# Gate and up products of eight middle chunks in three feed-forward layers, with the operands' roles exchanged

### What does this kernel compute?

```python
D_MODEL = 1024; SEQ = 256; D_FF = 2816
def swiglu(h, w_gate, w_up, w_down):
    return (jax.nn.silu(h @ w_gate) * (h @ w_up)) @ w_down

def modulated_sublayer(x, mod, g, b, fn, res_w):
    shift, scale, gate = mod[:, 0, None, :], mod[:, 1, None, :], mod[:, 2, None, :]
    y = fn(x * (1.0 + scale) + shift)
    return layer_norm(DEEPNORM_ALPHA * x + res_w * (1.0 + gate) * y, g, b)
```

### What does the change do?

In the last three FFNs, chunks 1 to 8 (units 2 to 17) are done with both tiles at once. For each of four blocks of 128 weight columns (two of gate, two of up) the block is stationary and all 256 tokens move, so gate lands in one bank and up in the other with inner channels on the partitions. The result needs no transposes and is split from the product in place. Silu, multiply and the two halves of the split are each one instruction of 512 elements per partition in place of two of 256. The down products of chunk c-1 follow the gate and up products of chunk c, for both tiles together. In the last FFN one multiplication of VectorE (`first_gate(0)`) moves from unit 17 to unit 18.

```diff
+                    def up_both(c):
+                        pe.wait_ge(hid_ready, ffn_units[s] + 2 * c)
+                        for b in range(4):
+                            for k in range(KD):
+                                j0 = base[s] + 3 * c + k // 4
+                                if b == 0 and k % 4 == 0:
+                                    slot_wait(j0)
+                                w = slice((k % 4) * 512 + b * P, (k % 4) * 512 + b * P + P)
+                                mm = product(G[b // 2][:, b % 2 * SEQ:(b % 2 + 1) * SEQ], w_hi[:, j0 % RING, w],
+                                             w_lo[:, j0 % RING, w], hT_hi[:, k, :], hT_lo[:, k, :], k == 0, k == KD - 1)
+                                if b == 3 and k == 3:
+                                    mm.then_inc(freed(j0), 1)
+                            if b % 2:
+                                mm.then_inc(gu_done, 1)
...
                     else:
                         up(0)
                         enter_second(s, 1)
-                    for i in range(BACK - 1 if s == 0 else 0, LAST):
+                        up(1)
+                        down(0, frees=second_half(1))
+                        turn(1)
+                        for c in range(1, NCH - 2):
+                            up_both(c)
+                            if c > 1:
+                                down(2 * c - 2, frees=freed(base[s] + 3 * c + 1))
+                            down(2 * c - 1, frees=freed(base[s] + 3 * c + 1) if c == 1 else None)
+                        up(BOTH.stop)
+                        down(BOTH.stop - 2)
+                        down(BOTH.stop - 1)
+                    for i in range(BACK - 1 if s == 0 else BOTH.stop, LAST):
...
+                    def silu_both(c):
+                        act.wait_ge(gu_done, ffn_units[s] + 2 * c + 1)
+                        nc.scalar.activation(sg[:, :, :], G[0][:, :].rearrange("p (q n) -> p q n", q=2), ACT.Silu)\
+                            .then_inc(silu_done, 2)
+                    def take_hi_both(c):
+                        old = base[s] + 3 * c - 1
+                        act.wait_ge(hid_ready, ffn_units[s] + 2 * c + 2)
+                        act.wait_ge(slot_free[old % RING], sum(not free_by_piece(j) for j in range(old % RING, old + 1, RING)))
+                        nc.scalar.activation(fT_hi[:, :, :].rearrange("p t (q n) -> p q t n", q=2),
+                                             hid[:, :, :].rearrange("p q (t n) -> p q t n", t=2), ACT.Copy)\
+                            .then_inc(fT_hi_ready, 2)
...
+                    def hidden_both(c):
+                        dve.wait_ge(silu_done, ffn_units[s] + 2 * c + 2)
+                        dve.wait_ge(gu_done, ffn_units[s] + 2 * c + 2)
+                        dve.wait_ge(fT_ready, ffn_units[s] + 2 * c)
+                        nc.vector.tensor_tensor(hid[:, :, :], sg[:, :, :], G[1][:, :].rearrange("p (q n) -> p q n", q=2),
+                                                ALU.mult).then_inc(hid_ready, 2)
+                    def take_lo_both(c):
+                        dve.wait_ge(hid_ready, ffn_units[s] + 2 * c + 2)
+                        dve.wait_ge(fT_hi_ready, ffn_units[s] + 2 * c + 2)
+                        nc.vector.tensor_tensor(fT_lo[:, :, :].rearrange("p t (q n) -> p q t n", q=2),
+                                                hid[:, :, :].rearrange("p q (t n) -> p q t n", t=2),
+                                                fT_hi[:, :, :].rearrange("p t (q n) -> p q t n", q=2).bitcast(F32),
+                                                ALU.subtract).then_inc(fT_ready, 2)
```

More of the change, by code:

```diff
@@ L296, in build, with in_both, turned_count @@
         LAST = len(UNITS) - 1
+        BOTH = range(2, 2 * NCH - 4)
+        def in_both(s, i):
+            return s > 0 and i in BOTH
+        def turned_count(s, i):
+            if s == 0:
+                return i + 1
+            n = len(UNITS) + (len(UNITS) - len(BOTH)) * (ffn_units[s] // len(UNITS) - 1)
+            return n + i + 1 - (len(BOTH) if i >= BOTH.stop else 0)
         GATED = (base[last_sub] + 3 * NCH - 4, base[last_sub] + 3 * NCH - 1)
@@ L1040, in take_hi @@
                     def take_hi(i):
-                        act.wait_ge(hid_tr, ffn_units[s] + i + 1)
+                        act.wait_ge(hid_tr, turned_count(s, i))
                         nc.scalar.activation(fT_hi[:, i % 2, :], T[i % 2][:, 0:CW], ACT.Copy).then_inc(fT_hi_ready, 1)
@@ L1064, in _ @@
                     for i in range(BACK if s == 0 else 0, LAST + 1):
+                        if in_both(s, i):
+                            if i % 2:
+                                silu_both(i // 2)
+                                take_hi_both(i // 2)
+                            for n in mid_slots(i) + end_slots(i):
+                                split_hi(base[s] + n)
+                            continue
                         if i == 0:
@@ L1883, in hidden @@
                         dve.wait_ge(silu_done, ffn_units[s] + i + 1)
+                        if s > 0 and BOTH.stop <= i < BOTH.stop + 2:
+                            dve.wait_ge(fT_ready, ffn_units[s] + BOTH.stop)
                         if s == 0 and 2 <= i < BACK:
@@ L1921, in _ @@
                             enter_first_half(s)
-                        if i != 1:
+                        if in_both(s, i):
+                            if i % 2:
+                                hidden_both(i // 2)
+                        elif i != 1:
                             hidden(i)
@@ L1927, in _ @@
                             split_lo(base[s] + 31)
-                        if s == last_sub and i == 17:
-                            first_gate(0)
                         if s == last_sub and i == 18:
@@ L1938, in _ @@
                             split_lo(base[s] + 2)
-                        take_lo(i)
+                        if not in_both(s, i):
+                            take_lo(i)
+                        elif i % 2:
+                            take_lo_both(i // 2)
                         for n in mid_slots(i):
@@ L1949, in _ @@
                         if s == last_sub and i == 18:
+                            first_gate(0)
                             first_add(0)
```

### What did one profiled run look like?

One profiled execution on the slowest core, in us unless ns is written; L12 is line 12 of the kernel. 1 busy time (PEld: TensorE's weight loads), 2 busy tenths in 40 slices (PEclk: granted clock), 3 DMA queues, 4 the chain that ended last, 5 costly groups with the idle time before them and its releaser, 6 DMA issues.

```text
span 1015.1 us, 13208 instructions
## 1 busy us (share of the span) xinstructions
PE 996.6 (98%) x5019; PEld 823.0 (81%) x5019; DVE 810.3 (80%) x1234; ACT 507.7 (50%) x757; POOL 51.1 (5%) x101
## 2 busy tenths in 40 slices
PE   8999999999999999999999999999999999999997
PEld 6778888889978788888888888888878778888885
DVE  5989898689898888888779878877887896666485
ACT  3644345376767554343536343443587664434440
POOL 1000000013311000000000000000100000000000
PEclk9999999999999999999999999999999999999999
DMA  9999998548343599979848997974224449656531
GB/s 352 409 365 397 389 381 323 185 172 292 115 155 112 207 352 391 312 279 338 298 142 327 351 325 269 375 284 146 81 71 166 167 164 327 233 209 236 179 125 42
DMA packets 72546, 254.81 MB, mean 251 GB/s; under 512 B 8801, under 2 KB 10337, under 8 KB 72482
## 3 DMA queue, kind: packets, MB, share of 16 engines
q1 hardware_dynamic: 68946, 242.91, 66.0%
q0 software_dynamic: 3104, 10.39, 3.1%
q10 hardware_dynamic: 432, 0.66, 0.2%
HBM read 252.85 MB, written 1.07 MB: 250 GB/s over the span
## 4 chain that ended last, share of the span: by engine, by line
PE 89%; DVE 4%; DMA 2%; ACT 2%; issue 1%; SPq 0%; DVEq 0%; ACTq 0%
PE bank L2028 27%; PE bank L2032 27%; PE bank L2031 27%; PE bank L2471 2%; DMA arena<-in_ada_w_dram 2%; PE bank L2157 1%; PE bank L2179 1%; DMA w_raw<-in_w_dram 1%; PE bank L2168 1%; PE bank L2146 1%; PE bank L2257 1%; PE bank L2287 0%; DVE arena L1284 0%; DVE w_lo L1263 0%; PE bank L2014 0%
## 5 line engine op out<-in xcount | busy, mean ns | idle before, releaser
L1263 DVE TENSOR_TENSOR w_lo<-w_raw,w_hi 128x2048 fp32r<-128x2048 f32 (+2 forms) x165 | 345.6, 2112 | 23.5 <-ACT w_hi L916 23.5
L2028 PE MATMUL bank<-w_hi,hT_hi 128*128 128x512 f32 (+3 forms) x832 | 330.1, 397 | 2.2 <-DVE hT_lo L1319 1.1
L2032 PE MATMUL bank<-w_lo,hT_hi 128*128 128x512 f32 (+3 forms) x832 | 319.3, 384 | 0.0
L2031 PE MATMUL bank<-w_hi,hT_lo 128*128 128x512 f32 (+3 forms) x832 | 318.8, 383 | 0.0
L916 ACT ACTIVATE w_hi<-w_raw 128x2048 fp32r<-128x2048 f32 (+3 forms) x156 | 288.8, 1854 | 40.8 <-DMA w_raw<-in_w_dram 26.3
L2028 PEld LDWEIGHTS bank<-w_hi,hT_hi 128*128 128x128 f32 x832 | 156.3, 188 | 34.9 <-DVE hT_lo L1319 3.9
L2032 PEld LDWEIGHTS bank<-w_lo,hT_hi 128*128 128x128 f32 x832 | 156.3, 188 | 30.9
L2031 PEld LDWEIGHTS bank<-w_hi,hT_lo 128*128 128x128 f32 x832 | 156.8, 188 | 26.9
L1038 ACT ACTIVATE arena<-bank 128x256 f32<-128x256 f32 x88 | 33.6, 382 | 272.5 <-PE bank L2032 272.5
L1284 DVE SCALAR_TENSOR_TENSOR arena<-arena,c_row 128x1024 f32<-128x1024 f32 x131 | 155.8, 1218 | 8.8 <-DMA arena<-in_ada_w_dram 8.7
L2028 PE MATMUL bank<-w_hi,fT_hi 128*128 128x512 f32 x352 | 138.0, 392 | 0.9 <-DVE fT_lo L1891 0.9
(11 more groups left out here) (258 smaller groups left out, 929.6 us busy)
## 6 DMA issues: line engine op xcount, KB each, us to landing
w_raw<-in_w_dram SPq DMA_DIRECT2D x306, 512.0 KB, 5.5
arena<-in_ada_w_dram SPq DMA_DIRECT2D x132, 512.0 KB, 7.5
m_o<-in_ada_w_dram SPq DMA_DIRECT2D x10, 512.0 KB, 7.1
gate_row<-gate_scratch POOLq DMA_DIRECT2D x6, 512.0 KB, 5.1
arena<-in_ln_g_dram POOLq DMA_DIRECT2D x6, 512.0 KB, 4.7
arena<-in_ln_b_dram POOLq DMA_DIRECT2D x6, 512.0 KB, 6.8
w_raw<-in_w_dram SPq DMA_DIRECT2D x8, 256.0 KB, 2.8
w_raw<-in_w_dram SPq DMA_DIRECT2D x8, 192.0 KB, 2.8
```

The source lines that it names most:

```text
L1263: op = nc.vector.tensor_tensor(w_lo[:, j0 % RING, c], raw_of(j0)[:, c], w_hi[:, j0 % RING, c].bitcast(F32), ALU.subtract)
L2028: mm = nc.tensor.matmul(dst, a_hi, b_hi, start=start, stop=False)
L2031: nc.tensor.matmul(dst, a_lo, b_hi, start=False, stop=False)
L2032: return nc.tensor.matmul(dst, a_hi, b_lo, start=False, stop=stop)
```

### How fast was the old version?

| | |
|---|---|
| time, median of 3 runs | 1017.18 us (1016.81 to 1017.81) |
| the profiled execution | 1016.78 us, span 1015.1 us |
| busy share of the span | TensorE matmul 98%, its weight loads 81%, VectorE 80%, ScalarE 50%, GpSimd 5% |
| granted TensorE clock | 0.998 |
| chain that ended last | TensorE 89%, VectorE 4%, DMA 2%, ScalarE 2%, issue 1% |

### What was predicted before the run?

TensorE's stream was taken as the bound: 14.7 us more for narrow matmuls, 11.3 us less for transposes, net 3.4 us slower, with small stalls likely at chunk 1. Forecast 1021.3 us, range 1018.8 to 1025.5.

### Faster or slower?

The edit cost 0.83% of the run time.

The changed kernel takes 1026.12 us (median of 4 executions, 1024.01 to 1026.97) against 1017.11 us before: the ratio is 1.0083, with a 95% interval of 1.007 to 1.0095. It is 9.0 us slower, where 4.1 us were forecast with an upper bound of 8.3 us (1025.5 us).

The account below looks back on a forecast made before the run.

Parts of the forecast that it names:

- The direction: Whole kernel: predicted slower, with chances 0.80 slower, 0.12 same and 0.08 faster.
- the two large terms: TensorE's stream over 24 chunks: twice the instructions add 14.7 us; 48 pairs of transposes dropped save 11.3 us.
- The narrow matmuls: Gate and up products on TensorE: 10.91 us becomes 11.52 us per chunk, 14.7 us more for 24 chunks.
- The transposes that go: TensorE, after the down matmuls: 48 pairs at about 0.235 us each are dropped, 11.3 us less.
- The net of the two: TensorE's stream over 24 chunks: longer matmul streams less the saved transposes leave the kernel 3.4 us slower.
- The tight place at chunk 1: Before chunk 2: VectorE's product ready about 561.6, wanted at 561.9; small stalls likely, up to about a microsecond per FFN.
- ScalarE and VectorE: In the changed chunks: their shorter work brings nothing, as neither ends a wait there.

### Why was the prediction wrong?

The changed kernel took 1026.12 us against 1017.11 us; 1021.3 us had been forecast, with a range up to 1025.5 us. The direction and the two large terms held; a wait was sized too small, and what the clock does after such a wait had no term.

- **The narrow matmuls** (96 of 256 columns for 48 of 512, forecast 14.7 us more). Right. With these matmuls of the kernel before cut in two and nothing else changed, it took 1032.51 us, 15.2 us more. This is the main cause of the outcome: the interval goes from 0.2273 us only to 0.120 us when the columns are halved. At half, 0.114 us, the stream would have cost nothing, by estimate, and the change would have gained.
- **The transposes that go** (48 pairs at 0.235 us, forecast 11.3 us less). Held as far as the runs tell: the changed kernel without its one new wait (taken away by issuing modulation loads later in the second FFN) took 1021.61 us, 10.9 us less than the narrow matmuls alone. The traces agree: a chunk of the narrow matmuls with its two pairs of transposes takes 2 x 8.72 us, and a middle chunk of the changed kernel 16.98 us, 0.46 us less, or 0.23 us a pair. The two kernels differ in the order of the work as well, so this is read from a difference and was not isolated.
- **The net of the two** (forecast 3.4 us). Without that wait the change costs 4.3 us; done only in the third and fourth FFN it cost 3.06 us, 1.5 us for each. A chunk in the middle is 0.15 us longer, 1.2 us per FFN. The rest lies in chunk 1, whose narrow stream takes 11.87 us and not 11.51, with a short wait (0.22 us) for the low part of its second weight slot in it.
- **The tight place at chunk 1** (forecast: only 12 down matmuls stand between chunk 1 and chunk 2, VectorE's product would just be in time, and small stalls of up to about a microsecond per FFN were likely; the forecast time holds about 0.7 us for all three). This step failed. The estimate was worked out from VectorE's order in the third FFN, and there it held: the product was done at 567.64 us, and chunk 2 began at 568.49 without a wait. In the second FFN a load that the estimate did not look at comes later. The code there issues three modulation loads ahead of the load of slot 7, the second of chunk 2's weight slots, and ScalarE can start on that slot only 12.5 us after chunk 1's first matmul (373.08 against 360.55), where in the third FFN it is 8.7 us (562.56 against 553.88). Silu and the product that frees the banks stand behind that slot, so TensorE waits 2.65 us, 2.8 us over its usual interval. With the three loads issued behind that slot and not ahead of it, and four later pieces put off, the slot lands 3.4 us earlier, the wait is gone and the time is 1021.61 us; with the four pieces put off alone the wait stayed. With the loads left late and only silu and the product put ahead of that slot's work, the wait falls to 0.57 us and the time to 1022.48 us. So the late load and the order behind it make the wait together, and either remedy takes most of it away.
- **The clock** (no term). Behind the wait the granted clock of the profiled execution is at half, and chunk 2's stream takes 13.10 us in place of 11.51, 1.6 us. It does not fall behind every such wait: three of the changed kernel's four executions had a mean granted clock of 0.996 over the span, as the profiled one, and took 1026.02 to 1026.97 us; the fourth had 0.998 and took 1024.01 us. With the four later pieces put off and the wait unchanged (2.70 us), one had 0.996 (1026.41 us) and three 0.998 (1024.18 to 1025.14 us). In the profiles without half clock there the mean is 0.998 or 0.999. So by these times the wait alone would have left the kernel inside the range, and the clock, in three executions of four, took it out; what decides whether the clock falls stays open.
- **ScalarE and VectorE** (forecast: their shorter work brings nothing). Held: TensorE's stream is longer although VectorE is busy 4 us less.

Together: 3 x 1.5 us for the stream, 2.8 us for the wait and 1.6 us for the clock are 8.9 us of the 9.0 measured. That fit is closer than the data allow. From the starts of TensorE's rows in the two profiled executions, the second FFN loses 5.7 us, the third 1.3 us and the fourth 1.6 us, and another 0.6 us is there by the end of the first FFN, which the change leaves alone; by the same point the five other kernels are 0.1 to 0.65 us behind.

### What carries over to other kernels?

Before exchanging which operand moves, count the matmuls and not only the columns: here a matmul had a fixed part next to its columns, and twice the instructions cost more than the transposes that they saved. When a new order pulls a stage forward, ask of every buffer that it reads when its load lands and what was issued ahead of it, in each place where the code runs: here one of three FFNs issued its loads in another order, and the estimate had been made from another one. In an engine's fixed order, an operation that frees a bank should not stand behind one that may wait for a load: with silu and the product put ahead, the wait here fell from 2.65 to 0.57 us.

### What did the runs show of the hardware?

- Two intervals give a line: 0.2273 us at 512 columns and 0.120 us at 256 make about 0.42 ns per column and 13 ns per matmul, an estimate from these two intervals; no third width tests the line, and where the 13 ns go no run shows. The Trainium skill, page "TensorE: Matmul & The Clock Gate", section "Wait — 56ns, not 53.3ns?", gives N / 2.4 GHz and about 2.5 ns more for warm matmuls back to back; the trace does not agree with that fixed part in this stream, where every matmul loads weights of its own. By the figures of that page of the Trainium skill a chunk's narrow stream would, by estimate, have been 0.12 us longer and not 0.61, and the change faster; the measurement decides.
- Behind the wait the narrow matmuls started 0.213 us apart, 256 columns at the lower level of 1.2 GHz. The same section of that page of the Trainium skill states N / 1.2 GHz with nothing on top at that level, and here the trace agrees.
- A wait of this length did not always bring the clock down: after 2.65 us the clock was at 0.51 in the changed kernel's profiled execution, and after 2.70 us, with four modulation loads put off, it stayed at 1.00. The rows are of the changed kernel and of that other one, the clock the first number after the busy times:

```profile
377.90:381.00 3.10, 3.02 (x14) 3.02 (x15) 3.10 (x7) 2.43 (x2) 0.00 (x0) 0.51 1.02 407
377.50:381.00 3.50, 3.40 (x28) 3.40 (x29) 3.50 (x7) 3.37 (x3) 0.00 (x0) 1.00 0.77 263
```

- Among the loads of one queue, the order of issue decided what landed when: three pieces of 0.5 MB moved from ahead of a slot's load to behind it brought the slot 3.4 us earlier (369.32 against 372.71 us), and four pieces taken away behind it did next to nothing for it (372.71 against 373.08 us, in an execution that was 0.4 us ahead already).
